# Expert weights of a mixture-of-experts layer: gate/up matrix in two 4 MB transfers instead of four of 2 MB

### What does this kernel compute?

```python
gu = xb @ w_gate_up[e] + b_gate_up[e]          # w_gate_up[e]: 1024 x 2048, 8 MB
gate, up = gu[:, :D_FF], gu[:, D_FF:]
gate = jnp.minimum(gate, SWIGLU_LIMIT)
up = jnp.clip(up, -SWIGLU_LIMIT, SWIGLU_LIMIT)
glu = gate * jax.nn.sigmoid(SWIGLU_ALPHA * gate)
y = ((up + 1.0) * glu) @ w_down[e] + b_down[e]  # w_down[e]: 1024 x 1024, 4 MB
return y * wts[:, None]                         # added to the rows of its tokens
```

### What does the change do?

The ring is cut in four pieces instead of six: gate/up in two of 4 slots, down in two of 2 slots as before. In a gate/up piece each partition holds four neighbouring rows of the matrix (32 KB) instead of two (16 KB), so chunk k takes every fourth row of half the matrix, and the transposes of the tokens follow. TensorE waits for a gate/up piece, and gives it free, every four chunks instead of every two. The counts that the engines wait for are set to the number of pieces.

```diff
-NPAIR = NSLOT // 2
-GPAIR = KC // 2
+PIECES = ((0, 4), (4, 4), (8, 2), (10, 2))
+NPIECE, GPIECE = len(PIECES), 2
...
-        def pair(i):
-            return ring[:, 2 * i * UNIT:2 * (i + 1) * UNIT]
+        def piece(i):
+            first, n = PIECES[i]
+            return ring[:, first * UNIT:(first + n) * UNIT]
...
-        GU = A["w_gate_up"].rearrange("e (m p r) f -> e m p (r f)", p=P, r=2)
+        GU = A["w_gate_up"].rearrange("e (m p r) f -> e m p (r f)", p=P, r=4)
...
-            for i in range(NPAIR):
-                if 2 * i < FSLOT:
-                    sp.wait_ge(*consumed(N_FRONT - FSLOT + 2 * i))
-                    sp.wait_ge(*consumed(N_FRONT - FSLOT + 2 * i + 1))
+            for i, (first, n) in enumerate(PIECES):
+                if first < FSLOT:
+                    for u in range(first, first + n):
+                        sp.wait_ge(*consumed(N_FRONT - FSLOT + u))
...
-                for i in range(NPAIR):
-                    sp.wait_ge(S["moe_used"], NPAIR * last + (i + 1))
+                for i in range(NPIECE):
+                    sp.wait_ge(S["moe_used"], NPIECE * last + (i + 1))
                     expert_unit(i, g, d)
...
-                    d0 = 2 * P * (q // 2) + q % 2
-                    last = nc.tensor.transpose(bank[3][:, q * P:(q + 1) * P], xrow[:, d0:d0 + 2 * P - 1:2], ident)
+                    last = nc.tensor.transpose(bank[3][:, q * P:(q + 1) * P], xrow[:, q:q + 4 * P - 3:4], ident)
...
-                    if k % 2 == 0:
-                        pe.wait_ge(exp_loaded[k // 2], 16 * (e + 1))
+                    if k % 4 == 0:
+                        pe.wait_ge(exp_loaded[k // 4], 16 * (e + 1))
...
-                    if k % 2 == 1:
+                    if k % 4 == 3:
                         last.then_inc(S["moe_used"], 1)
```

More of the change, by code:

```diff
@@ L249, in layer_kernel @@
         loaded = [sem(f"slot{i}_loaded") for i in range(FSLOT)]
-        exp_loaded = [sem(f"pair{i}_loaded") for i in range(NPAIR)]
+        exp_loaded = [sem(f"piece{i}_loaded") for i in range(NPIECE)]
         names = """ones_ready zeroed consts cT_in xT_in norm_in small_in sn_in mr late_in bias_in bias_split
@@ L369, in expert_unit @@
             def expert_unit(i, gate_up, down):
-                src = gate_up[i] if i < GPAIR else down[i - GPAIR]
-                sp.dma_start(pair(i), src).then_inc(exp_loaded[i], 16)
-            for i in range(NPAIR):
-                if 2 * i < FSLOT:
-                    sp.wait_ge(*consumed(N_FRONT - FSLOT + 2 * i))
-                    sp.wait_ge(*consumed(N_FRONT - FSLOT + 2 * i + 1))
+                src = gate_up[i] if i < GPIECE else down[i - GPIECE]
+                sp.dma_start(piece(i), src).then_inc(exp_loaded[i], 16)
+            for i, (first, n) in enumerate(PIECES):
+                if first < FSLOT:
+                    for u in range(first, first + n):
+                        sp.wait_ge(*consumed(N_FRONT - FSLOT + u))
                 else:
@@ L1166, in job @@
                     if q == 0:
-                        pe.wait_ge(exp_loaded[GPAIR + hh], 16 * (e + 1))
+                        pe.wait_ge(exp_loaded[GPIECE + hh], 16 * (e + 1))
                     for half in range(2):
                         last = mm(bank[2][64 * half:64 * half + 64, :], actT[:, q, 64 * hh:64 * hh + 64],
-                                  pair(GPAIR + hh)[:, q * 1024 + 512 * half:q * 1024 + 512 * half + 512],
+                                  piece(GPIECE + hh)[:, q * 1024 + 512 * half:q * 1024 + 512 * half + 512],
                                   start=False, stop=(c == KC - 1))
@@ L1600, in job @@
                 select_tokens(slot_q[:, bass.ds(q * (2 * SLOTS), SLOTS)], RT[:, :, bass.ds(e, 1)])
-                v.wait_ge(S["moe_used"], NPAIR * j + GPAIR)
+                v.wait_ge(S["moe_used"], NPIECE * j + GPIECE)
                 TS(gm, bank[0], LIMIT, None, ALU.min).then_inc(S["gm_ready"], 1)
@@ L1621, in job @@
                 xg_copy(j + 1)
-                v.wait_ge(S["moe_used"], NPAIR * (j + 1))
+                v.wait_ge(S["moe_used"], NPIECE * (j + 1))
                 V.tensor_copy(ysb, bank[2]).then_inc(S["y_ready"], 1)
```

### What did one profiled run look like?

One profiled execution on the slowest core, in us unless ns is written; L12 is line 12 of the kernel. 1 busy time (PEld: TensorE's weight loads), 2 busy tenths in 40 slices (PEclk: granted clock), 3 DMA queues, 4 the chain that ended last, 5 costly groups with the idle time before them and its releaser, 6 DMA issues.

```text
span 1315.2 us, 15080 instructions
## 1 busy us (share of the span) xinstructions
PE 1229.2 (93%) x5720; PEld 517.4 (39%) x5721; DVE 400.7 (30%) x839; ACT 155.5 (12%) x261; POOL 49.3 (4%) x71
## 2 busy tenths in 40 slices
PE   5999999988999999999999999999999999999995
PEld 1334888864333333333333333333333333333331
DVE  2294331635622223222232222222222222322224
ACT  2221211532100000000010000000100000100001
POOL 4000000116000000000000000000000000000000
PEclk9889999888999999999999999999999999999999
DMA  9946412324599949999999999999997799999993
GB/s 338 415 158 266 182 65 97 132 69 192 216 420 429 429 166 429 429 428 427 430 429 428 428 429 430 428 429 429 429 429 334 324 430 429 427 429 430 427 427 156
DMA packets 39560, 454.17 MB, mean 345 GB/s; under 512 B 5657, under 2 KB 7769, under 8 KB 10257
## 3 DMA queue, kind: packets, MB, share of 16 engines
q1 hardware_dynamic: 37328, 447.77, 81.2%
q0 software_dynamic: 2208, 6.09, 1.5%
HBM read 452.77 MB, written 1.06 MB: 345 GB/s over the span
## 4 chain that ended last, share of the span: by engine, by line
PE 62%; DMA 29%; DVE 6%; issue 2%; ACT 1%; SPq 1%; DVEq 0%; ACTq 0%
DMA ring<-in_w_gate_up 27%; PE bank L1139 25%; PE bank L1169 11%; PE bank L777 6%; PE bank L826 5%; PE bank L1096 3%; DMA ring<-in_w_mod 2%; PE bank L1031 2%; PE bank L734 2%; PE bank L1004 1%; PE bank L1152 1%; PE bank L1105 1%; DVE sS L1610 1%; DVE sS L1607 1%; DVE sS L1604 1%
## 5 line engine op out<-in xcount | busy, mean ns | idle before, releaser
L1139 PE MATMUL bank<-ring,fB 128*64 128x512 f32 x2176 | 478.9, 593 | 19.4 <-DMA ring<-in_w_gate_up 18.0
L1139 PEld LDWEIGHTS bank<-ring,fB 128*64 128x64 f32 x2176 | 153.5, 137 | 324.8 <-issue 275.1
L1169 PE MATMUL bank<-ring,modrow 128*64 128x512 f32 x1088 | 246.7, 595 | 0.0
L1603 DVE TENSOR_SCALAR fB<-bank 128x512 f32<-128x512 f32 x34 | 23.5, 692 | 417.8 <-PE bank L1139 417.8
L1169 PEld LDWEIGHTS bank<-ring,modrow 128*64 128x64 f32 x1088 | 75.0, 136 | 134.0 <-issue 127.3
L694 ACT ACTIVATE sS<-fB 128x512 f32<-128x512 f32 x34 | 21.4, 631 | 894.0 <-DVE fB L1603 894.0
L777 PE MATMUL bank<-hA,ring 128*128 128x512 f32 (+1 forms) x192 | 70.9, 527 | 0.0
L1118 PE MATMUL bank<-modrow,fB 64*128 64x512 f32 x280 | 69.6, 615 | 0.8 <-DVE modrow L1623 0.8
L1096 PE MATMUL bank<-cB,fB 128*64 128x512 f32 x280 | 67.8, 605 | 1.0 <-DVE fB L1574 1.0
L826 PE MATMUL bank<-ring,hA 128*128 128x256 f32 x256 | 60.6, 399 | 0.0
L1593 DVE COPY fB<-bank 128x512 f32<-128x512 f32 x35 | 24.2, 692 | 101.5 <-PE bank L1105 101.5
(11 more groups left out here) (310 smaller groups left out, 838.1 us busy)
## 6 DMA issues: line engine op xcount, KB each, us to landing
ring<-in_w_gate_up SPq DMA_DIRECT2D x128, 2048.0 KB, 19.6
ring<-in_w_down SPq DMA_DIRECT2D x64, 2048.0 KB, 17.9
ring<-in_w_mod SPq DMA_DIRECT2D x24, 1024.0 KB, 19.8
ring<-in_w_in SPq DMA_DIRECT2D x12, 1024.0 KB, 8.7
ring<-in_w_out SPq DMA_DIRECT2D x4, 1024.0 KB, 8.1
gB<-mod_rows POOLq DMA_DIRECT2D x4, 512.0 KB, 5.6
hA<-in_b_moe POOLq DMA_DIRECT2D x3, 384.0 KB, 8.1
hA<-in_xT SPq DMA_DIRECT2D x1, 1024.0 KB, 6.6
```

The source lines that it names most:

```text
L1139: last = mm(b[64 * half:64 * half + 64, :], xg[:, k, :], w[:, col + 512 * half:col + 512 * half + 512], start=(first and k == 0), stop=(k ...
L1169: last = mm(bank[2][64 * half:64 * half + 64, :], actT[:, q, 64 * hh:64 * hh + 64], pair(GPAIR + hh)[:, q * 1024 + 512 * half:q * 1024 + 5 ...
```

### How long did it take before?

| | |
|---|---|
| median of 3 runs | 1315.37 us (1315.21 to 1316.35) |
| profiled execution | 1316.99 us, its span 1315.2 us |
| TensorE busy | 1229.2 us (93%) |
| share of the chain that ended last | PE 62%, DMA 29%, DVE 6% |
| TensorE idle before L1139, for gate/up weights | 18.0 us in 22 waits |
| transfers of w_gate_up | 128 of 2048 KB, median 19.6 us from issue to landing |
| transfers of w_down | 64 of 2048 KB, median 17.9 us |

### What did the forecast say?

The prediction took TensorE (27.55 us a job) and the weight stream (29.39 us an expert) as alternating limits in the expert stage. Its terms summed as 1315.4 + 13.8 + 0.8 - 4.0 = 1326 us, range 1320 to 1331.

### What happened to the run time?

The kernel now needs 0.82% more time.

The changed kernel took 1327.65 us (median of 4 runs, 1325.17 to 1328.12) against 1315.86 us for the kernel before in the same comparison: 11.8 us more, ratio 1.0082, 95% interval 1.0067 to 1.0096. The profiled execution took 1328.12 us, with a span of 1326.4 us.

A forecast was written before the change was run, and what follows sets the result against it.

The forecast's parts named there:

- Restart 3.44 us later, twice: At the weight stream's two restarts: each waits for four chunks instead of two, adding 3.44 us each.
- 3.44 us more matmuls behind the landing, twice: At the ends of the two transfer-bound stretches: the last piece's matmuls behind its landing double, adding 3.44 us each.
- A first transfer wait ahead of the first stop, 0.8 us: In the last job before the stream's first stop: with less lead, the stretch runs into the transfer, estimated +0.8 us.
- The stream doesn't run dry in between: Between restart and stop: TensorE is later against the stream by 3.4 us, against over ten of slack in the ring.
- Longer packets give back 0.15 us an expert, 4 us in all: In the weight stream: 32 KB rows reach 431 GB/s against 428, saving 0.15 us an expert, -4.0 us over 27.
- the fixed 9 ns a packet: In the DMA engines: about 9 ns fixed per packet, from 311 and 612 ns for 8 and 16 KB rows.
- The rival: In the weight stream: 32 KB rows 4% faster, 27 experts give back 21 us, 1309 us; chance of faster 0.05.
- the sum: Over the whole kernel: +13.8 us for stretch ends, +0.8 for an earlier transfer wait, -4.0 for longer packets, giving 1326 us.

### Why the loss came as predicted

**Main cause.** The weights' stream and TensorE take turns as the limit: TensorE needs 27.55 us a job, the stream 29.2 to 29.4 us an expert. The stream stops twice, in the second jobs of the two experts that have one, and restarts when the first piece is given free. With pieces of four chunks the piece is given free 7.05 us after that job's gate/up begins instead of 3.62, and behind the last landing of a transfer-bound stretch stand 7.11 us of matmuls instead of 3.68. That is 3.43 us at each of four places, 13.7 us in all; the 4 MB transfers gave some of it back, since an expert's weights then came in 29.22 us instead of 29.38. With the wait alone made coarse, the kernel took 1321.7 us, with the release alone 1324.7 us, with both 1334.0 us, all against 1315.6 us; with the new layout alone 1316.2 us. The 18.5 us of both hold, by its trace, 1.7 us from a transfer wait ahead of the first stop and 1.7 us of matmuls at a lower clock beside the 13.7. Larger pieces cost time at the ends of the stream, not on the way.

**The prediction, point by point.** It gave 1326 us (1320 to 1331); 1327.65 us was measured.

- *Restart 3.44 us later, twice.* Shown: 7.05 against 3.62 us after the start of the job's gate/up, in the changed kernel and with the release alone.
- *3.44 us more matmuls behind the landing, twice.* Shown at the landing itself (7.11 against 3.68 us). Over the whole stretches, the wait alone brought +2.6 and +3.6 us.
- *A first transfer wait ahead of the first stop, 0.8 us.* The changed kernel's trace has it: the job whose gate/up began at 424.78 us was followed by one that waited for weights until 459.89 us. By the jobs' pace of 27.54 us that job's gate/up would have begun at 452.32 us and the next one's at 479.86 us; it began at 480.79 us, 0.93 us later.
- *The stream doesn't run dry in between.* Shown: with the coarse release alone an expert still took 29.36 to 29.41 us, and from 700 to 950 us the changed kernel moved 430 GB/s. The slack can be estimated from the kernel before: a piece of 2 MB landed 19.6 us after its issue, and by itself takes 4.9 us at 428 GB/s, so that some 14.7 us of transfers stood ahead of it in the queue.
- *Longer packets give back 0.15 us an expert, 4 us in all.* The pace went from 29.38 to 29.22 us, 0.16 us an expert. With the wait and release coarse and 16 KB packets it stayed at 29.38 us, and so it did with the layout alone. So it comes with the 4 MB transfers of 32 KB packets; whether the packet's length or the smaller number of transfers does it was not tried apart, and the fixed 9 ns a packet, from which the term was worked out, is not shown by itself. Against the kernel with wait and release coarse and 2 MB transfers, the changed one is 3.0 us shorter from the first restart to the second stop and 3.2 us from the second restart to the end of gate/up, of which 1.7 us are slow matmuls of the other: 4.5 us in all, where 4 were put down.
- *The rival: 32 KB rows stream 4% faster than 16 KB rows, and the kernel takes 1309 us.* It did not happen. Gate/up came at about 432 GB/s by the pace (8.39 MB in 29.22 us less 9.79 us for down, if down kept its rate of 428 GB/s), about 1% faster.

**What the sum missed.** From the first gate/up matmul to the end, the traces differ by 9.35 us, where the sum was 10.6. Most of the gap lies between the first restart and the second stop: that stretch came out 0.54 us shorter, where +3.4 us (coarse wait) and about -2.9 us (faster stream) were due. All five other traces have it 0.6 to 1.2 us shorter than the same terms give from the kernel before, the one with the layout alone too (525.95 against 526.56 us), so the profiled execution of before was probably long there; why stays open.

The traces' difference also holds 1.85 us from ahead of the experts. The work there is the same but for one thing that the prediction left out: the first expert's gate/up pieces wait for four slots each, so their transfers start at 201.19 us instead of 177.54. That explains little of it. 1.17 us were there before either time (the same group of matmuls began at 116.28 instead of 115.11 us), in neither trace did the first expert's matmuls wait for weights, and with the coarse release alone, where the first load is as before, the first gate/up matmul came 1.21 us later than in the kernel before. In the six traces it came between 338.85 and 341.49 us, so that most of this is spread between executions; whether the later load has a part in the other 0.68 us is not shown.

The terms of the sum are borne out one by one, but that 1326 us came within 2 us of the measured time is partly luck: single executions differ by as much ahead of the experts alone.

The Trainium skill (Perfetto Trace Analysis, DMA Optimizations) gives both sides of this trade: larger transfers use the memory's bandwidth better, and splitting into smaller chunks may let some start sooner. The runs here size them: 0.16 us an expert for the first, 3.43 us at each of four places for the second.

### What carries over to other kernels?

Before merging transfers in a stream that is already near its best rate, count how often it stops and restarts: each restart is late by the work on the added part of a piece, and each end of a transfer-bound stretch has that work once more behind the last landing. Where a ring is refilled in place, piece size sets both the wait and the release; the two can be priced apart by making each coarse alone, with the transfers left as they are. The gain of larger transfers is a rate times the bytes, so it is read from the pace per block in the middle of a stretch (29.38 against 29.22 us here), never from the whole time.

### What did the hardware show that was not expected?

An idle time of TensorE of 2 us was in some places followed by a lower clock, and in others not. In the changed kernel one gate/up piece landed 0.7 us later than the others (22.64 us in the chain instead of 21.91), TensorE stood idle for 2.2 us, and then its clock fell. These are the windows (length, busy us by engine, PEclk, DMA share, GB/s):

```profile
1258.00:1262.00 4.00, 1.81 (x10) 0.44 (x8) 0.00 (x0) 0.00 (x0) 0.00 (x0) 1.00 0.91 389
1262.00:1266.00 4.00, 4.00 (x14) 1.27 (x14) 0.00 (x0) 0.00 (x0) 0.00 (x0) 0.64 1.03 438
1266.00:1270.00 4.00, 4.00 (x18) 1.16 (x18) 0.00 (x0) 0.00 (x0) 0.00 (x0) 0.93 1.01 430
```

The granted clock fell to a mean of 0.64, and 32 matmuls took 8.81 us instead of 7.11. Here the loss vanished, since TensorE was waiting for the stream anyway: the next wait on the chain shrank from 21.91 to 20.73 us. In the kernel with wait and release coarse the same fell on the last job after 2.0 us of idle time, and its 1.70 us went straight to the end.

The length of the idle time alone did not decide it. One job earlier in that same kernel TensorE had waited 2.15 us for weights, and the clock stayed full:

```profile
1262.00:1266.00 4.00, 1.85 (x10) 0.74 (x10) 0.00 (x0) 0.00 (x0) 0.00 (x0) 1.00 1.02 434
1266.00:1270.00 4.00, 4.00 (x20) 1.55 (x18) 0.00 (x0) 0.00 (x0) 0.00 (x0) 1.00 0.99 422
```

With the wait alone made coarse, the last job's wait of 2.0 us did not lower it either (1.00 in the windows around it). What decides it stays open here.

Idle times of this length came with the coarse wait: the longest single wait for gate/up weights was 1.3 us in the kernel before, 1.2 us with the release alone made coarse, and 2.0 to 2.2 us in the three kernels whose wait is coarse. They came near the end, where in all six traces the last gate/up piece landed 0.4 to 0.9 us later than the pace gives; why is open too. The Trainium skill (TensorE: Matmul & The Clock Gate, Part 1: The HAM clock gate) has two levels, 1.2 GHz when idle and 2.4 GHz when busy; the means between them in these windows agree with a clock that was low for part of each.
